# Splitting each chunk of weights in one GpSimd instruction instead of two, in a 1-core transformer kernel

## The diff under test

GpSimd's two subtractions for a chunk (columns 0 to 1023, and 1024 to its end) become one over all its columns, and the semaphore `split` counts chunks, not halves. TensorE waits for a chunk once, where it waited for each half that it came to.

```diff
-        split = signal("split", [(c, h) for c in range(NCHUNK) if SPLIT[c] for h in range(2) if SIZE[c] > HALF * h])
+        split = signal("split", [c for c in range(NCHUNK) if SPLIT[c]])
...
                 for c in range(NCHUNK):
                     if SPLIT[c]:
                         pool.wait_ge(*chunk_landed(c))
-                        for h in range(2):
-                            a, b = HALF * h, min(SIZE[c], HALF * (h + 1))
-                            if a < b:
-                                nc.gpsimd.tensor_tensor(w_low[:, c % SLOTS, a:b], ring[:, c % SLOTS, a:b],
-                                                        w_high[:, c % SLOTS, a:b], ALU.subtract
-                                                        ).then_inc(split.by((c, h)), 1)
+                        n = SIZE[c]
+                        nc.gpsimd.tensor_tensor(w_low[:, c % SLOTS, 0:n], ring[:, c % SLOTS, 0:n], w_high[:, c % SLOTS, 0:n],
+                                                ALU.subtract).then_inc(split.by(c), 1)
...
-                def weights(c, a, b):
-
-                    for h in range(a // HALF, (b - 1) // HALF + 1):
-                        if (c, h) not in seen:
-                            seen.add((c, h))
-                            pe.wait_ge(*split.at((c, h)))
+                def weights(c):
+
+                    if c not in seen:
+                        seen.add(c)
+                        pe.wait_ge(*split.at(c))
...
-                    weights(c, a, a + m)
+                    weights(c)
...
-                        weights(c, a, a + n)
+                        weights(c)
```

More of the change, by code:

```diff
@@ L34 @@
 SLOT = 2048
-HALF = 1024
 STAGES = ("F0", "A0", "F1", "F2", "A1", "F3", "N1", "B0", "B1", "N2")
```

## What the kernel has to compute

```python
for l in range(2):                                  # first block
    x = x + 0.5 * swiglu(rms_norm(x, ffn1_norm[l]), w_gu, w_down)      # stages F0, F2
    x = x + hybrid_mixer(rms_norm(x, mix_norm[l]), ...)                # stages A0, A1
    x = x + 0.5 * swiglu(rms_norm(x, ffn2_norm[l]), w_gu, w_down)      # stages F1, F3
x = rms_norm(x, final_norm)                                            # N1
for l in range(2):                                  # second block, stages B0, B1
    h = rmsnorm(x, norm_g[l])
    ys = [windowed(h), latent(h), compressed_and_selected(h), stick_breaking(h)]   # each gated
    merged = sum(sigmoid(h @ w_merge[l, i] + b_merge[l, i]) * (ys[i] @ w_branch[l, i]) for i in range(4))
    x = x + merged @ w_out[l]
return rmsnorm(x, final_norm_g)                                        # N2
```

## The kernel as it stood

| what | value |
|---|---|
| profiled execution, its own time | 1651.31 us |
| its span | 1649.5 us |
| TensorE matmuls busy | 1594.4 us (97%) |
| VectorE / ScalarE busy | 504.5 / 366.6 us |
| chain that ended last | PE 95%, DVE 2%, ACT 1%, POOL 0% |
| TensorE (PE) waiting for `w_low` of GpSimd | 1.0 us, once |
| TensorE waiting for `diag`, from ScalarE / from VectorE | 10.0 us in 10 / 2.3 us in 6 waits |

### Profiler output for the unedited kernel

The page is one execution under the profiler, slowest core; times in us unless marked ns, Lnnn a source line. Parts: engine busy times, 40 slices in busy tenths (PEclk is TensorE's granted clock), DMA queues, the critical chain, the costliest instruction groups (busy, mean ns, idle before and its releaser), DMA issues.

```text
span 1649.5 us, 32224 instructions
## 1 busy us (share of the span) xinstructions
PE 1594.4 (97%) x14172; PEld 1396.0 (85%) x14172; DVE 504.5 (31%) x1128; ACT 366.6 (22%) x902; POOL 1000.3 (61%) x542
## 2 busy tenths in 40 slices
PE   7999999999999999999999999979999999999998
PEld 5888788887888888878888888868788887788887
DVE  3111264343110211125534311133433233533323
ACT  2111124212110211111422211023333122324212
POOL 6777555666777577764566677744165664346571
PEclk9999999999999999999999999979989999989999
DMA  9565444554555465544455555534354554434461
GB/s 358 202 205 205 141 173 160 179 205 163 200 203 203 176 214 201 201 167 154 162 176 201 178 201 198 197 104 158 132 175 144 198 179 164 150 127 167 173 205 52
DMA packets 42619, 294.90 MB, mean 179 GB/s; under 512 B 4720, under 2 KB 6256, under 8 KB 7792
## 3 DMA queue, kind: packets, MB, share of 16 engines
q1 hardware_dynamic: 42480, 292.84, 50.9%
HBM read 291.78 MB, written 1.05 MB: 178 GB/s over the span
## 4 chain that ended last, share of the span: by engine, by line
PE 95%; DVE 2%; ACT 1%; issue 1%; POOL 0%; DMA 0%; SPq 0%; DVEq 0%; ACTq 0%
PE ps L510 27%; PE ps L511 27%; PE ps L512 27%; PE ps L528 2%; PE ps L530 1%; PE ps L529 1%; PE ps L760 1%; PE ps L596 1%; PE ps L602 1%; PE ps L614 1%; PE ps L588 1%; PE ps L586 0%; DVE diag L1199 0%; POOL w_low L486 0%; DMA ring<-in_w 0%
## 5 line engine op out<-in xcount | busy, mean ns | idle before, releaser
L486 POOL TENSOR_TENSOR w_low<-ring 128x1024 f16<-128x1024 f32 (+2 forms) x538 | 1000.1, 1883 | 616.6 <-DMA ring<-in_w 616.5
L510 PE MATMUL ps<-hP,ring 128*128 128x256 f16 (+1 forms) x2976 | 820.5, 276 | 14.1 <-DVE hP L1209 11.7
L511 PE MATMUL ps<-hP,ring 128*128 128x256 f16 (+1 forms) x2976 | 819.9, 276 | 0.0
L512 PE MATMUL ps<-hP,w_low 128*128 128x256 f16 (+1 forms) x2976 | 819.3, 275 | 0.0
L510 PEld LDWEIGHTS ps<-hP,ring 128*128 128x128 bf16 (+1 forms) x2976 | 294.7, 99 | 62.3 <-DVE hP L1209 13.8
L511 PEld LDWEIGHTS ps<-hP,ring 128*128 128x128 bf16 (+1 forms) x2976 | 294.7, 99 | 36.9
L512 PEld LDWEIGHTS ps<-hP,w_low 128*128 128x128 f16 (+1 forms) x2976 | 294.9, 99 | 36.6
L511 PE MATMUL ps<-work,ring 128*128 128x256 f16 x1088 | 296.7, 273 | 0.0
L510 PE MATMUL ps<-work,ring 128*128 128x256 f16 x1088 | 296.5, 272 | 0.0
L512 PE MATMUL ps<-work,w_low 128*128 128x256 f16 x1088 | 296.3, 272 | 0.0
L1242 DVE TENSOR_TENSOR ps<-work,ps 128x256 f32<-128x256 f32 x88 | 37.8, 429 | 342.1 <-PE ps L512 312.0
(11 more groups left out here) (199 smaller groups left out, 1142.2 us busy)
## 6 DMA issues: line engine op xcount, KB each, us to landing
ring<-in_w SPq DMA_DIRECT2D x268, 1024.0 KB, 4.8
con<-in_const SPq DMA_DIRECT2D x1, 2732.0 KB, 16.6
gm<-in_gm SPq DMA_DIRECT2D x2, 1024.0 KB, 16.9
ring<-in_w SPq DMA_DIRECT2D x2, 640.0 KB, 5.9
ring<-in_w SPq DMA_DIRECT2D x2, 560.0 KB, 3.9
ring<-in_w SPq DMA_DIRECT2D x2, 544.0 KB, 3.7
xT<-in_x SPq DMA_DIRECT2D x4, 256.0 KB, 3.8
out<-work SPq DMA_DIRECT2D x8, 128.0 KB, 2.0
```

Of the source, the lines that this page charges most:

```text
L486: nc.gpsimd.tensor_tensor(w_low[:, c % SLOTS, a:b], ring[:, c % SLOTS, a:b], w_high[:, c % SLOTS, a:b], ALU.subtract).then_inc(split.by((c ...
L510: nc.tensor.matmul(bank, w_high[:, slot, a:a + m], rhs(k, 0), start=(k == 0), stop=False)
L511: nc.tensor.matmul(bank, w_high[:, slot, a:a + m], rhs(k, 1), start=False, stop=False)
L512: mm = nc.tensor.matmul(bank, w_low[:, slot, a:a + m], rhs(k, 0), start=False, stop=(k == kt - 1))
```

## A guess before measuring

TensorE, busy 97% of the span, was taken to set the end. Norms 5.4 us, start 0.6 and softmax 0.5 gave +6.5 us on 1652.3, so 1658.8 us, range 1654.5 to 1664.0.

## Measured

The edit cost 0.74% of the run time.

| kernel | time, us | runs |
|---|---|---|
| before | 1652.29 (1650.93 to 1653.81) | 5 |
| changed | 1663.12 (1662.77 to 1669.75) | 5 |

The change makes the kernel slower: 10.8 us by the medians, and a ratio of 1.0074 with a 95% interval of 1.0062 to 1.0085, which is 12.2 us. The medians alone give a ratio of 1.0066; one execution of the changed kernel took 1669.75 us, which lifts the other figure; the other four took 1662.77 to 1663.82 us. The profiled execution of the changed kernel took 1662.77 us, with a span of 1660.7 us.

The account below looks back on a forecast made before the run.

Parts of the forecast that it names:

- TensorE sets the end, and fewer GpSimd instructions and fewer waits of TensorE buy nothing: Whole kernel: TensorE is busy 97% of the span, GpSimd idle 616.6 us; the 268 waits removed lie under queued matmuls.
- VectorE's diag multiply ends when the running GpSimd instruction ends: Norms: long multiplies end 0.1 us after a GpSimd instruction, whose length goes from 1.88 to about 3.75 us.
- The norms of F1, F2 and F3 pay 1.87 + 1.62 + 1.87 = 5.4 us of added wait: Norms at 373.57, 553.50, 913.30: VectorE meets a first half and now waits for the second too, 5.4 us in all.
- The start costs 0.6 us: Start: TensorE waits for chunk 1's second half until 17.85 us anyhow, then has three more matmuls left, 0.6 us.
- a way to the other side: Three norms and start: splits shift, VectorE meets second halves, TensorE's clock rises earlier; 1651.8 us, not slower.
- B0 and B1 lengthen by 0.5 us together: Softmax of B0 and B1: diag pairs (3.4 and 3.6 us) lengthen by 2 to 4 us; VectorE has room, 0.5 us for both.

## Looking back

### Why the prediction had the direction right and the size too small

The prediction was 1658.8 us, 6.5 us more than before, with a range up to 1664.0 us. Measured were 1663.12 us by the median; the ratio of 1.0074, at 12.2 us, stands for 1664.5 us. The main cause is this: some VectorE instructions that start while GpSimd splits weights end only when that GpSimd instruction does (within 0.1 us), and one such GpSimd instruction now takes 3.6 us and not 1.9 us. TensorE, at a standstill meanwhile, waited 8.4 us longer in all (1.7 us of it in the first norm, where it cost nothing), and its stretches at 1.2 GHz became 3.4 us longer in four places. With the instructions cut in halves again, and TensorE's single wait for a chunk kept, the kernel took 1654.15 us (ratio to before 1.0009, interval 0.9999 to 1.0019).

1. *TensorE sets the end, and fewer GpSimd instructions and fewer waits of TensorE buy nothing.* Right. GpSimd's busy time fell by 38.8 us and became idle time. With quarters of a chunk it was busy 117 us longer than with whole chunks, and the kernel took 1650.84 us. With only four of the 270 instructions cut in halves, and TensorE still waiting once for a whole chunk, it took 1651.36 us (ratio to before 0.9994, 0.9985 to 1.0003).

2. *VectorE's diag multiply ends when the running GpSimd instruction ends.* Right. In the norm at the start of stage F3 the GpSimd instruction ended at 916.76 and the multiply at 916.83 us; with quarters of a chunk no diag multiply of a norm took over 0.84 us, with whole chunks the longest took 3.49 us. The Trainium skill ("SBUF — State Buffer", section "Who interferes with whom") says that the two engines share one pair of SBUF ports, held by one instruction to its end, and that multiplies by a scalar like this one can be of the kind that needs it. The traces agree as to the wait. No run changed what this multiply reads, so why it is held is not shown here.

3. *The norms of F1, F2 and F3 pay 1.87 + 1.62 + 1.87 = 5.4 us of added wait.* The waits were too high and the clock was missing; that the sum came out near is luck. The kernel's lag grew by 2.2 + 0.4 + 2.5 = 5.1 us in these norms, of which the waits are only 1.4 + 0.3 + 1.3 = 3.0 us and the rest is mostly clock. One instruction for a whole chunk took 3.60 us, not the 3.75 us of two halves, and at F1 and F3 the multiply was wanted 0.3 to 0.4 us later within it than before. At F2 the split began 0.6 us earlier than before, while its multiply was wanted 0.7 us later, so it was held for 1.15 us in all and not the 2.6 us of the prediction. The sum took both times as fixed, and they shift with the landing of the chunks and with the lag gathered so far. At F1 and F3, TensorE's stretch at 1.2 GHz around the norm was 6.8 and not 3.4 us long (at F3 a mean granted clock of 0.77 over 15 us, where it was 0.89). With only the two GpSimd instructions that VectorE met there cut in halves, both stretches were 3.4 us again. The prediction put no price on that.

4. *The start costs 0.6 us.* It cost nothing. The multiply did end 1.8 us later than before, as predicted, and TensorE began its first matmul with the weights at 16.42 and not at 14.62 us, but with only a 0.24 us wait of its weight loads for GpSimd in place of two waits. The matmuls came to follow each other every 0.11 and not 0.21 us two microseconds earlier, at 19.4 and not 21.4 us, and by 22 us it was 0.8 us ahead. The prediction had this mechanism only as a way to the other side.

5. *B0 and B1 lengthen by 0.5 us together, since only the softmax's pairs of diag multiplies are held, 2 to 4 us longer.* This is the step that failed. From a small product in the softmax of each on, the two stages added 3.7 + 3.3 = 7.0 us, 2.0 + 1.6 us of it longer waits and most of the rest stretches at 1.2 GHz of 13.7 and not 10.2 us. The pairs hardly changed (3.42 to 3.50 us, 3.60 to 3.76 us), as they had waited through both halves of a split before already. What the prediction left out is that small product, of 128 by 8 elements, with both inputs in SBUF and right ahead of the softmax's probabilities on which TensorE waits. Before, it took 0.29 and 0.28 us, because the first half of a split ended 0.3 us after it began; its short duration hid that it was held at all (with no GpSimd instruction running it took 0.17 us). Now it takes 2.33 us in B0 and 1.92 us in B1. With one of its inputs moved to PSUM, under a GpSimd instruction of the same 3.60 us, it took 0.17 us and the kernel 1654.27 us (1.0011, 1.0002 to 1.0021). The same section of the Trainium skill says that a VectorE instruction with two SBUF inputs contends with a GpSimd instruction that reads SBUF, and one with a single SBUF input doesn't, outside the modes that use both port pairs. By that rule the product pays and its PSUM variant doesn't, as measured.

That these few meetings are all of it was shown by cutting in halves only the instructions that VectorE met there. With the two at the products cut, the kernel took 1657.45 us; with the two in the norms of F1 and F3 cut, 1657.70 us; with all four of 270 cut, 1651.36 us (0.9994, 0.9985 to 1.0003). By the medians the two pairs give back 5.7 and 5.4 us, and the four together 11.8 us; by the ratios 8.1, 6.4 and 13.2 us. So the parts add up to within about 1.5 us.

What stays open is what sets the length of the stretches at 1.2 GHz in B0 and B1. In B0 it was 10.2 us before, 13.7 us in the changed kernel, and 6.8 us in the variant with one input in PSUM, though TensorE's waits for the probabilities were nearly the same there as before (1.5 and 1.7 us in both stages). The two ways of freeing the products also gave back different amounts, 5.7 us with the GpSimd instructions cut and 8.9 us with the input moved. The mean granted clock was 0.974 in six of the nine executions of the first, and 0.975 or 0.976 in all ten of the second. No run tried to hold everything else fixed there.

### What to carry to other kernels

Where GpSimd and VectorE both work on SBUF, look at the length of one GpSimd instruction: in these runs it was the longest hold-up of a small VectorE instruction on the critical path (a diag multiply took up to 0.84, 1.77 and 3.72 us, where it takes 0.29 us alone, under instructions of 1.04, 1.88 and 3.60 us). Merging two instructions nearly doubled it, though GpSimd had time to spare. Look not only for VectorE instructions that take long in the profile: list those with two SBUF inputs and those whose duration varies for one shape, and ask at which moment of a GpSimd instruction each one starts. Here, cutting only the four GpSimd instructions that were met brought back all of the loss (1651.36 us), and reading one input of the product from PSUM brought back 8.9 us, though the norms still waited.

### What the runs showed of the hardware

A GpSimd subtraction on 128 partitions took 1.04 us for 512 columns, 1.88 us for 1024 and 3.60 us for 2048, so about 1.7 ns for a column and 0.15 to 0.2 us for the instruction. Under a GpSimd instruction of 3.60 us, a VectorE product of 8 columns took 2.33 us with two SBUF inputs (it started 1.30 us into that instruction and ended with it) and 0.17 us with one of them in PSUM. For the multiply in the first norm a few tenths of a microsecond decided between the kernels measured: started 0.2 or 0.3 us ahead of the first split, it took 0.29 us; started 0.2 us behind it, 3.49 us; and recorded 0.05 us ahead of it, 3.72 us. And a wait of TensorE that vanishes can come back elsewhere: at the start, a diag multiply that slipped in ahead of the first split took 0.29 and not 3.49 us, and TensorE then stood waiting for the splits of the first two chunks for 4.4 us.
